# Convolution sums kept in PSUM, a new order of the first steps, and one gate unit per step in an eight-core hybrid encoder layer

### What is the reference?

```python
def causal_dwconv(x, w, b):              # width 4 in the recurrent branch
    k_w = w.shape[0]
    s = x.shape[1]
    xp = jnp.pad(x, ((0, 0), (k_w - 1, 0), (0, 0)))
    y = b
    for k in range(k_w):
        y = y + w[k] * xp[:, k:k + s]
    return y

def rg_lru(x, w_a, b_a, w_x, b_x, lam):
    bsz, s, _ = x.shape
    xb = x.reshape(bsz, s, N_LRU_BLOCKS, LRU_BLOCK)
    r = jax.nn.sigmoid(jnp.einsum('bshi,hij->bshj', xb, w_a).reshape(bsz, s, D_LRU) + b_a)
    i = jax.nn.sigmoid(jnp.einsum('bshi,hij->bshj', xb, w_x).reshape(bsz, s, D_LRU) + b_x)
    log_a = -LRU_C * r.astype(jnp.float32) * jax.nn.softplus(-lam.astype(jnp.float32))
    a = jnp.exp(log_a)
    mult = jnp.sqrt(-jnp.expm1(2.0 * log_a))
    u = mult * (i * x).astype(jnp.float32)
    # h_t = a_t * h_(t-1) + u_t, over all of the sequence
    ...

def hybrid_mixer(x, w_in, b_in, ...):
    z = x @ w_in + b_in
    q, k, v, xl, gl = jnp.split(
        z, [D_ATTN, 2 * D_ATTN, 3 * D_ATTN, 3 * D_ATTN + D_LRU], axis=-1)
    y_attn = chunk_band_attention(q, k, v, rel_table)
    xl = causal_dwconv(xl, lconv_w, lconv_b)
    y_lru = rg_lru(xl, w_a, b_a, w_x, b_x, lam) * jax.nn.gelu(gl)
    y = jnp.concatenate([y_attn, y_lru], axis=-1)
    return y @ w_out + b_out

def reference(x, ...):                   # x: (1, 2048, 1024) float32, one layer
    h = layer_norm(x, ln_in_g, ln_in_b)
    mix = hybrid_mixer(h, ...)
    h = layer_norm(ALPHA * h + mix, ln1_g, ln1_b)
    ffn = conv_gated_ffn(h, ...)
    return layer_norm(ALPHA * h + ffn, ln2_g, ln2_b)
```

### What does the change do?

Four things change in the front. The evacuation that scales by the last tap writes back into its PSUM bank; two of the other taps add there, and only the last one writes `xc`. So ACT no longer waits for `xc` to come free (DVE does, ahead of its last tap), and PE may refill the bank only when the convolution is done. The first gate product stays in PSUM too. Each step from 2 on takes the gate unit `s - 2`; before, from step 6 on, the third step of a block took none and the fourth took two. And at the start the identity matrix is loaded earlier, GpSimd forms the low part of one weight tile, part of a small polynomial and the first convolution come earlier on DVE, `xc_low` comes earlier in steps 0 and 1 on GpSimd, and ACT evacuates before it normalises in steps 1 and 2, and normalises first in step 3.

```diff
-POOL_JOBS = {JOB_V[1], JOB_V[3], JOB_OUT + 5, JOB_OUT + 7}
+POOL_JOBS = {3, JOB_V[1], JOB_V[3], JOB_OUT + 5, JOB_OUT + 7}
...
-        if s < 6 or s % NA not in (2, 3):
-            return [s - 2] if s >= 2 else []
-        return [s - 3, s - 2] if s % NA == 3 else []
+        return [s - 2] if s >= 2 else []
...
                 load_x(t)
+            sp.dma_start(ident[:, :], io["ident"]).then_inc(ident_in, 16)
             load_job(0)
-            sp.dma_start(ident[:, :], io["ident"]).then_inc(ident_in, 16)
             load_job(1)
...
             done_norm = N0 + len(TILE_OF_BLOCK[1])
+            for j in sorted(POOL_JOBS)[:1]:
+                weights_lo(j)
             norm_of(N0)
...
                 xl_head(s)
+                if s < 2:
+                    xc_low(s)
                 for _ in norm_tiles(s):
...
                     input_u(i)
-                xc_low(s)
+                if not (s < 2):
+                    xc_low(s)
                 for i in now[1:]:
...
-                if s >= 3:
-                    act.wait_ge(xc_lo_done, s - 2)
-                    act.wait_ge(gate_in, s - 2)
-                nc.scalar.activation(xc[s % 3][:, 0:n], bank(2 + s % 2)[:, 0:n], ACT.Identity,
+                nc.scalar.activation(bank(2 + s % 2)[:, 0:n], bank(2 + s % 2)[:, 0:n], ACT.Identity,
                                      scale=col("taps", NA * (CW - 1) + c), bias=conv0[:, late, c:c + 1]
...
                     h_high(b, k)
+                if s == 3:
+                    for _ in norm_tiles(s - 1):
+                        normalise(done_norm)
+                        done_norm += 1
                 for i in gate_units(s):
                     gates(i)
-                for _ in norm_tiles(s - 1) if s else ():
+                if s in (1, 2, 3):
+                    xl_evacuate(s)
+                for _ in norm_tiles(s - 1) if s and s != 3 else ():
                     normalise(done_norm)
                     done_norm += 1
-                xl_evacuate(s)
+                if s == 0 or s >= NA:
+                    xl_evacuate(s)
                 if s == 0:
...
                 n = BLOCKS[b][1]
-                dst = xc[s % 3][:, 0:n]
+                sums, dst = bank(2 + s % 2)[:, 0:n], xc[s % 3][:, 0:n]
+                tap = lambda k, to: v.scalar_tensor_tensor(to, xl[:, s % 2, k:k + n], col("taps", NA * k + c), sums,
+                                                           ALU.mult, ALU.add)
                 dve.wait_ge(xc_in, s + 1)
                 dve.wait_ge(xl_ready, s + 1)
-                for k in range(CW - 1):
-                    if k:
-                        own.wait()
-                    step = v.scalar_tensor_tensor(dst, xl[:, s % 2, k:k + n], col("taps", NA * k + c), dst,
-                                                  ALU.mult, ALU.add)
-                    if k < CW - 2:
-                        own.did(step)
-                step.then_inc(conv_done, 1)
+                for k in range(CW - 2):
+                    own.did(tap(k, sums))
+                    own.wait()
+                if s >= 3:
+                    dve.wait_ge(xc_lo_done, s - 2)
+                    dve.wait_ge(gate_in, s - 2)
+                tap(CW - 2, dst).then_inc(conv_done, 1)
                 dve.wait_ge(conv_done, s + 1)
...
                 dve.wait_ge(gate_act_done, s + 1)
+                i = bank(6 + s % 2)[:, 0:n]
+                v.scalar_tensor_tensor(i, i, 1.0, xc[s % 3][:, 0:n], ALU.add, ALU.mult).then_inc(gate_in, 1)
+                dve.wait_ge(gate_in, s + 1)
                 if b > 0:
                     dve.wait_ge(u_done, NA * (b - 1) + c + 1)
-                own_inflow = inflow[:, c, 0:n]
-                v.scalar_tensor_tensor(own_inflow, bank(6 + s % 2)[:, 0:n], 1.0, xc[s % 3][:, 0:n],
-                                       ALU.add, ALU.mult).then_inc(gate_in, 1)
-                dve.wait_ge(gate_in, s + 1)
-                v.scalar_tensor_tensor(own_inflow, decay[:, c, 0:n], 1.0, own_inflow, ALU.add, ALU.mult
+                v.scalar_tensor_tensor(inflow[:, c, 0:n], decay[:, c, 0:n], 1.0, i, ALU.add, ALU.mult
                                        ).then_inc(recur_ready, 1)
...
                 a, a2, acc = soft[:, 2, :], soft[:, 3, :], rate[:, 0, :]
-                for d in (9, 7, 5, 3):
+                for d in (5, 3):
                     chain(v.scalar_tensor_tensor(acc, acc, 1.0 / d, a2, ALU.add, ALU.mult))
...
                 stats_of(n)
+            for d in (9, 7):
+                chain(v.scalar_tensor_tensor(rate[:, 0, :], rate[:, 0, :], 1.0 / d, soft[:, 3, :], ALU.add, ALU.mult))
             z1 = z_slot(NORM_ORDER[1])
...
             for j in range(4):
-                weights_lo(j)
+                if j not in POOL_JOBS:
+                    weights_lo(j)
                 h_partial(0, 2 * j)
...
             weights_lo(JOB_GATES)
+            convolve(0)
             for s in range(UNITS):
...
                     gated(i)
-                convolve(s)
+                if s:
+                    convolve(s)
                 if s in FRONT_JOBS:
...
                 if s >= 2:
-                    pe.wait_ge(xc_in, s - 1)
+                    pe.wait_ge(conv_done, s - 1)
                 if s == 0:
...
                 if s >= 2:
-                    pe.wait_ge(gate_in, s - 1)
+                    pe.wait_ge(recur_ready, s - 1)
                 for kind in range(2):
...
                 elif gr < 4:
-                    pe.wait_ge(xc_in, UNITS)
+                    pe.wait_ge(conv_done, UNITS)
                 elif GROUPS[gr - 4][0] == "g":
...
```

### What did one profiled run look like?

One profiled execution on the slowest core, in us unless ns is written; L12 is line 12 of the kernel. 1 busy time (PEld: TensorE's weight loads), 2 busy tenths in 40 slices (PEclk: granted clock), 3 DMA queues, 4 the chain that ended last, 5 costly groups with the idle time before them and its releaser, 6 DMA issues.

```text
span 582.9 us, 8635 instructions; the slowest of 8 cores (576.1 to 582.9 us)
## 1 busy us (share of the span) xinstructions
PE 527.8 (91%) x3183; PEld 478.7 (82%) x3183; DVE 434.3 (75%) x689; ACT 321.4 (55%) x494; POOL 207.7 (36%) x314
## 2 busy tenths in 40 slices
PE   1766999896999999999999999979999999999994
PEld 1755997695878889888889988779999999999993
DVE  5976899997878679741377644669889878888866
ACT  3767888987384766401476640146555565555520
POOL 1332647957453610720364330012122322332212
PEclk9767999898899999999999979979999999999998
DMA  7813071000001525140022063065565656655501
GB/s 221 254 74 109 2 227 63 2 0 1 1 1 42 162 97 182 54 145 1 10 72 73 2 219 106 1 224 182 193 205 199 200 182 180 200 191 167 166 1 73
DMA packets 18656, 65.30 MB, mean 112 GB/s; under 512 B 2211, under 2 KB 2739, under 8 KB 18614
## 3 DMA queue, kind: packets, MB, share of 16 engines
q1 hardware_dynamic: 18614, 64.75, 34.3%
HBM read 63.69 MB, written 1.05 MB: 111 GB/s over the span
## 4 chain that ended last, share of the span: by engine, by line
PE 66%; DVE 12%; POOL 6%; ACT 6%; issue 5%; DMA 3%; SPq 0%; DVEq 0%; POOLq 0%; ACTq 0%
PE pair L195 19%; PE pair L196 18%; PE pair L197 18%; PE pair L1620 5%; DMA z<-in_x 3%; DVE xc L1079 3%; PE pair L1563 2%; POOL state L636 2%; POOL xc_lo L627 2%; PE pair L1573 2%; ACT z L857 1%; POOL hT_lo L599 1%; DVE h_part L1066 1%; DVE stats L1030 1%; PE pair L1554 1%
## 5 line engine op out<-in xcount | busy, mean ns | idle before, releaser
L195 PE MATMUL pair<-h1T_hi,ffn_hi 128*128 128x258 f32 x352 | 100.7, 286 | 0.5 <-DVE h1T_lo L1326 0.5
L196 PE MATMUL pair<-h1T_lo,ffn_hi 128*128 128x258 f32 x352 | 100.3, 285 | 0.0
L197 PE MATMUL pair<-h1T_hi,ffn_lo 128*128 128x258 f32 x352 | 100.2, 285 | 0.0
L788 ACT ACTIVATE ffn_hi<-raw 128x1024 fp32r<-128x1024 f32 x66 | 69.8, 1060 | 53.1 <-PE pair L197 32.5
L761 POOL TENSOR_SCALAR up<-up,cols 128x2 f32<-128x2 f32 x44 | 45.8, 1042 | 137.7 <-ACT up L994 137.5
L1023 DVE TENSOR_TENSOR ffn_lo<-raw,ffn_hi 128x1024 fp32r<-128x1024 f32 x66 | 81.0, 1229 | 12.9 <-ACT ffn_hi L788 12.8
L195 PEld LDWEIGHTS pair<-h1T_hi,ffn_hi 128*128 128x128 f32 x352 | 67.4, 191 | 1.4 <-DVE h1T_lo L1326 0.6
L196 PEld LDWEIGHTS pair<-h1T_lo,ffn_hi 128*128 128x128 f32 x352 | 67.6, 192 | 0.8
L197 PEld LDWEIGHTS pair<-h1T_hi,ffn_lo 128*128 128x128 f32 x352 | 67.3, 191 | 0.0
L195 PE MATMUL pair<-hT_hi,wxl_hi 128*128 128x384 f32 (+2 forms) x160 | 58.6, 366 | 3.1 <-DVE hT_lo L1060 3.1
L196 PE MATMUL pair<-hT_lo,wxl_hi 128*128 128x384 f32 (+2 forms) x160 | 57.5, 360 | 0.0
(11 more groups left out here) (219 smaller groups left out, 1363.3 us busy)
## 6 DMA issues: line engine op xcount, KB each, us to landing
raw<-in_weights SPq DMA_DIRECT2D x95, 512.0 KB, 4.5
z<-in_x SPq DMA_DIRECT2D x16, 512.0 KB, 8.1
gain<-in_ln_g SPq DMA_DIRECT2D x2, 512.0 KB, 6.2
shift<-in_ln_b SPq DMA_DIRECT2D x2, 512.0 KB, 6.9
gain<-in_ln_in_g SPq DMA_DIRECT2D x1, 512.0 KB, 10.9
shift<-in_ln_in_b SPq DMA_DIRECT2D x1, 512.0 KB, 11.6
b_out<-in_b_out SPq DMA_DIRECT2D x1, 512.0 KB, 5.4
near_a<-in_near SPq DMA_DIRECT2D x1, 512.0 KB, 5.1
```

Of the source, the lines that this page charges most:

```text
L195: pe.matmul(out, w_hi, x_hi, start=start, stop=False)
L196: pe.matmul(out, w_hi, x_lo, start=False, stop=False)
L197: return pe.matmul(out, w_lo, x_hi, start=False, stop=stop)
L788: nc.scalar.activation(hi, raw[:, j % RAW_SLOTS, :], ACT.Copy, scale=weight_scale(j)).then_inc(w_hi_done, 1)
```

### How long did it take before?

| | before |
|---|---|
| median of 3 executions | 583.56 us (581.55 to 583.71) |
| profiled execution: its time / span of its slowest core | 584.72 us / 582.9 us |
| spans of the 8 cores | 576.1 to 582.9 us |
| busy over the span: PE, DVE, ACT, GpSimd | 527.8 us (91%), 434.3 us (75%), 321.4 us (55%), 207.7 us (36%) |

### What was predicted before the run?

PE was taken as the front's limit, losing time to waits. Gains of 4.7 + 2.7 + 2.5 + 1.5, with about 2 us from the clock against some 2 us for ACT, gave about 11 us: 572 us, range 564 to 580.

### What happened to the run time?

Change in run time: -0.43%.

| | before | changed |
|---|---|---|
| median | 583.14 us | 580.91 us |
| ratio to before, 95% interval | | 0.9957, 0.9937 to 0.9976 |
| profiled execution: its time / span of its slowest core | 584.72 / 582.9 us | 580.53 / 578.7 us |

What follows compares the result with a forecast made beforehand.

Steps and rivals of the forecast that it cites:

- The double gate: PE's 4.71 us wait at 144.68 us, first half of a gate pair: should go with one unit a step, 4.7 us.
- The normalised tile held up behind two gate units in step 11: PE's 2.67 us wait at 111.97 us, for a tile behind two gate units on ACT: should go, 2.7 us.
- The start: PE's waits at 34.82 and 52.51 us: to shrink by about 2.5 and 1.5 us.
- Normalising first in step 3: PE's 3.45 us wait at 52.51 us: about 1.5 us of it should go.
- the other wait: PE's 4.16 us at 34.82 us: to shrink by about 2.5 with the first convolution ahead of the delayed statistics.
- The taps: DVE's convolution: some 0.14 us less for each of three taps, about 0.4 us a step, none counted as PE time.
- The clock: PE's granted clock, 0.68 and 0.87 in the stretches with these waits: fewer gaps may give back about 2 us.
- The rival: ACT stands 4 to 5 us for a same-step scan in each of four blocks: about 589 us; chance of slower 0.08.
- the forecast's allowance of 2 us: Some 2 us set against the gains, for ACT waiting in steps 10, 14 and 18 for a scan of the same step.
- the first sentence of the forecast: PE should limit the front but loses time to waits; behind it PE is nearly full, so the end shifts about equally.

### Why was the prediction wrong?

The main cause: the one-unit gate steps, which were to bring most of the gain, cost time. With the old gate steps put back, the changed kernel took 578.05 us, 0.9916 of the kernel before instead of 0.9957; with the one-unit steps alone put into the kernel before it took 587.83 us, 1.0095 of it. They cost because, in the third step of each block from the second on, the moved unit stands on ACT, its table load with it, ahead of the evacuation that the convolution waits for. With the gate unit moved behind evacuation and convolution in these four steps, the changed kernel took 575.72 us, 0.9892 of before. (That this beats the old gate steps is not shown: the intervals, 0.9869 to 0.9914 and 0.9897 to 0.9935, overlap.) That the change came out faster at all is owed to the new start and the convolution in PSUM, not to the steps that were forecast to bring most of it.

- **The double gate, forecast 4.7 us.** The step that failed is "with one unit a step that result is a step old, and the wait should go". It failed twice. First, the gate product of unit 14, where PE had stood 4.71 us, needs two results, the gate result `inflow` of an earlier unit and the low part `xc_lo` of its own. In the kernel before the low part was ready only 0.85 us before PE went on, and with the one-unit steps alone PE still stood 4.10 us there, for the low part. Only the convolution in PSUM brought that to 2.9 us, and there it stayed with the gate unit moved behind the evacuation (2.95 us), since GpSimd, busy with other products, copied the ends of the evacuated block only 5.6 us after the evacuation. Second, the forecast followed the engines that the double unit held up in the fourth step of a block, and didn't ask what a unit displaces in the third. In step 6 the evacuation started 5.8 us behind ACT's preceding `hT_hi` instead of 2.3 us; with the gate unit behind it, it was 2.3 us again, and PE's wait of 1.95 us for `hT_lo` fell to 0.79 us, that of 1.79 us for the low part of unit 18 to 0.22 us. From 122 to 178 us PE's waits, as a mean of the 8 cores, fell only from 6.2 to 5.6 us.
- **The normalised tile held up behind two gate units in step 11, forecast 2.7 us.** Between 105 and 122 us the waits fell from 3.35 to 3.0 us: 1.0 us less for the tile, and 0.7 us more for DVE's `h_part`, against which 0.7 us for `h_part` went between 80 and 105 us. The wait does hang on the units ahead of the tile, for with the gate unit of step 10 moved to that step's end, two stood ahead of it again and PE waited 2.6 us as before; but one unit less took away only 1.0 us.
- **New waits, forecast none on PE.** Between 58 and 80 us PE had none before; now it waits 1.95 us for `hT_lo`, and on core 2 the granted clock was 0.63 in the stretch from 80 to 84 us behind it, with 512-column products at 0.63 us instead of 0.39 us. The start's lead is spent there: on the mean of the cores the evacuation of step 5 began 2.8 us earlier than before, that of step 8 0.5 us later.
- **The start, forecast 4 us.** PE's waits from 15 to 58 us fell from 13.3 to 11.0 us. Normalising first in step 3 took 1.6 of the 3.4 us there, as forecast (1.5). Of the other wait, 3.3 us for the first low part, 2.5 us were to go, but 2.7 us came in its place. Evacuation 1 came 4.1 us earlier, but PE then stood about 1.7 us for the first convolution, whose bank it needs, and 1.0 us for the weight tile that GpSimd took over (2.36 us there, 1.2 us on DVE before). The prediction named the first of these limits, not the second. With the old start in the changed kernel it took 586.69 us, 1.0069 of before.
- **The taps, forecast 0.14 us less each and no PE time.** 384 columns took 683 ns on the mean before and 622 and 615 ns after, so 0.06 to 0.07 us less. The prediction set a tap beside another instruction, one with a PSUM operand, and put the gap down to the operand. But the 683 ns mix two kinds: 16 taps on the 8 cores that ran beside a GpSimd product took 1.40 us on the mean, the other 176 took 618 ns. Some of the long ones come where PE waits for the result, and there they cost PE time: of two kernels with one-unit steps and the old start, without and with the sums in PSUM, PE waited 4.10 and 2.89 us at unit 14 and 2.83 and 1.79 us at unit 18. What the PSUM convolution is worth in the whole stays open: with it PE also waited 4.75 us for the first convolution where it had waited 3.18 us for the first low part, these two kernels ran at 1.0095 and 1.0069, with intervals that overlap, and it was not run alone.
- **The clock, forecast 2 us.** It rose in the two stretches that the prediction chose (0.68 to 0.90, 0.87 to 1.00) and fell from 1.00 to 0.63 in the one at 80 us. As a mean of the 8 cores it rose from 0.82 to 0.88 in the first 58 us and fell from 0.975 to 0.958 from there to 178 us.
- **The rival, ACT waiting for a scan of its own step.** It stayed small, as the changed kernel's waits show (us in total, times, longest; 60 to 178 us): the forecast's allowance of 2 us was enough. The line is ACT's, of the slowest core:

```profile
ACT decay L839 <- DVE carry L1123: 1.1, 2, 0.9
```

What held is the first sentence of the forecast, that what the front gives up shifts the end by as much: behind the front all six kernels took 402.5 to 403.5 us on the mean of their cores.

The table load that the one-unit steps put ahead of the evacuation took 1.28 us, and from the end of the preceding activation to the start of the tanh there were 1.3 us. The Trainium skill, ScalarE: Activation LUTs, What ACT_TABLE_LOAD costs, gives 1283 ns for the load and some 1380 ns more for a drain: this trace agrees on the load and shows no drain of that length at this place.

In the kernel before with one-unit steps alone the front ended 6.7 us later, and from the evacuation of step 5 on it took 116.1 instead of 110.1 us. 2.8 of these 6.0 us are PE's waits (10.4 to 13.2 us). In the other 3.2 us PE was busy longer with the same products, at a granted clock of 0.932 instead of 0.969 on the mean of the cores.

### What carries over to other kernels?

A wait can be booked as a gain only up to the next result that the waiting instruction needs: look up in the trace when each of its operands was ready, not only the one that came last. And a wait that an engine's double load causes can't be booked until it is said where the moved half goes: write down, for the step that receives it, what now stands behind it in program order and who waits for that. When a step takes on new work, put what others wait for (here the evacuation) ahead of it. Parts of a change with opposite signs are found fastest by running each alone and each left out; here a small net gain hid a loss of 0.4% and a gain of 0.8%.

### What did the runs show of the hardware?

The mean of a tap in SBUF was raised by a few long ones. All 60 taps of the kernel before (ns, minimum, median, maximum, core 2):

```profile
L1079 DVE SCALAR_TENSOR_TENSOR xc<-xl,cols,xc x60: 451/620/1668, 30.2 to 180.1; 128x384 f32<-128x384 f32 x24, 128x512 f32<-128x512 f32 x24, 128x256 f32<-128x256 f32 x12
```

and those of the changed kernel:

```profile
L1081 DVE SCALAR_TENSOR_TENSOR pair<-xl,cols,pair x40: 487/623/757, 30.4 to 178.0; 128x384 f32<-128x384 f32 x16, 128x512 f32<-128x512 f32 x16, 128x256 f32<-128x256 f32 x8
L1081 DVE SCALAR_TENSOR_TENSOR xc<-xl,cols,pair x20: 481/615/749, 31.4 to 178.8; 128x384 f32<-128x384 f32 x8, 128x512 f32<-128x512 f32 x8, 128x256 f32<-128x256 f32 x4
```

The medians are alike, 620 against 623 and 615 ns; what the PSUM operand takes away is the tail, 1668 against 757 and 749 ns. The tail lies where GpSimd multiplies the input of the recurrence at the same time. These are the three taps of unit 14 and the product beside them in the kernel before (core 2):

```profile
137.95 2.98 DVE L1079 SCALAR_TENSOR_TENSOR xc<-xl,cols,xc 128x384 f32<-128x384 f32 x3 [1.05 <-POOL conv_tail L620]
...
137.94 1.27 POOL L636 TENSOR_TENSOR state<-state,inflow 128x512 f32<-128x512 f32 x1
```

and in the changed kernel:

```profile
139.18 1.28 DVE L1081 SCALAR_TENSOR_TENSOR pair<-xl,cols,pair 128x384 f32<-128x384 f32 x2
140.50 0.61 DVE L1081 SCALAR_TENSOR_TENSOR xc<-xl,cols,pair 128x384 f32<-128x384 f32 x1
...
139.15 1.28 POOL L634 TENSOR_TENSOR state<-state,inflow 128x512 f32<-128x512 f32 x1
```

On all 8 cores of the kernel before, the 16 taps of 384 columns that overlap such a product took 1.13 to 1.67 us, and each of the other 176 at most 0.62 us. In the changed kernel 24 taps overlap one, and none took more than 0.62 us. The Trainium skill, VectorE: DVE Perf Modes, Two Vector instructions with no wait between them, says that an instruction with two SBUF tensor inputs reads the second through an interface that is shared with GpSimd; these traces agree, with 1.40 us on the mean beside the product, 618 ns without it, and 622 ns beside it with one input in PSUM.
